# More row buffers for the expert gathers, in place of three quarters of the DMA descriptors' scratch

### What does this kernel compute?

```python
def peer_tokens(xb, w_q, sub_keys, u_tab, v_tab):
    q = (xb @ w_q).reshape(t, PEER_HEADS, 2, PEER_DKEY_HALF)      # 8 heads
    s = jnp.einsum('thpd,hpnd->thpn', q, sub_keys)                # 128 keys in each half
    s1, i1 = lax.top_k(s[:, :, 0], PEER_TOPK)                     # top 16 of each half
    s2, i2 = lax.top_k(s[:, :, 1], PEER_TOPK)
    ...
    idx = jnp.take_along_axis(cidx, sel, axis=-1)                 # 16 of 16384 experts per head
    g = jax.nn.softmax(sc, axis=-1)
    u_sel = jnp.take(u_tab, idx, axis=0)                          # rows of 1024 floats
    hid = jnp.einsum('td,thkd->thk', xb, u_sel)
    a = g * jax.nn.gelu(hid, approximate=False)
    return jnp.einsum('thk,thkd->td', a, jnp.take(v_tab, idx, axis=0))
```

### Which lines change?

The per-partition scratch for DMA descriptors is set to 4096 bytes; it was 16384. The ring of U rows has 8 buffers of 4 KB per partition, one more; the ring of V rows has 10, two more. The order of all stages is the same, as are the gathers and what is computed.

```diff
-NU, NV = 7, 8
+NU, NV = 8, 10
...
-    nc = bacc.Bacc("TRN2", target_bir_lowering=False, num_devices=1)
+    nc = bacc.Bacc("TRN2", target_bir_lowering=False, num_devices=1, dynamic_dma_scratch_size=4096)
```

### What did one profiled run look like?

One profiled execution on the slowest core, in us unless ns is written; L12 is line 12 of the kernel. 1 busy time (PEld: TensorE's weight loads), 2 busy tenths in 40 slices (PEclk: granted clock), 3 DMA queues, 4 the chain that ended last, 5 costly groups with the idle time before them and its releaser, 6 DMA issues.

```text
span 3616.5 us, 28348 instructions
## 1 busy us (share of the span) xinstructions
PE 2438.9 (67%) x8364; PEld 999.6 (28%) x8364; DVE 2348.9 (65%) x5973; ACT 786.7 (22%) x1403; POOL 2133.1 (59%) x2201
## 2 busy tenths in 40 slices
PE   7547748989855467878554588878965455756546
PEld 4313313443411123334111124334331112211111
DVE  1576596557688876565786766555678776654552
ACT  4104112553100022231000131544200111200012
POOL 0265565556666666666666666555666666666661
PEclk9778869988866679989766799987977767887778
DMA  6599999989989999999999999998999999999993
GB/s 234 211 387 380 357 359 350 336 302 347 376 333 354 353 383 412 414 382 399 360 358 350 363 358 403 362 342 299 398 386 338 366 361 361 412 389 371 365 377 131
DMA packets 330209, 1277.02 MB, mean 353 GB/s; under 512 B 37380, under 2 KB 38404, under 8 KB 322760
## 3 DMA queue, kind: packets, MB, share of 16 engines
q0 software_dynamic: 313344, 1140.99, 83.2%
q1 hardware_dynamic: 16712, 134.21, 9.3%
HBM read 1267.45 MB, written 6.82 MB: 352 GB/s over the span
## 4 chain that ended last, share of the span: by engine, by line
PE 30%; DVE 28%; issue 15%; another core or an unknown queue 9%; POOL 7%; DMA 6%; ACT 5%; DVEq 0%; POOLq 0%; ACTq 0%; SPq 0%
DVE urows L1313 11%; PE experts L1615 9%; PE bank L1585 9%; DMA vrows<-in_peer_v,idx_v 4%; POOL urows L902 4%; POOL vrows L902 4%; PE bank L1595 3%; PE att_out L1585 2%; DVE work L1198 2%; DMA urows<-in_peer_u,idx 1%; DVE part L1274 1%; DVE work L1264 1%; DVE diag L1350 1%; DVE work L1268 1%
## 5 line engine op out<-in xcount | busy, mean ns | idle before, releaser
L1615 PE MATMUL experts<-vrows,diag 128*64 128x512 f32 (+1 forms) x3896 | 1220.7, 765 | 824.2 <-DVE diag L1350 329.3
L1313 DVE CUSTOM_DVE_ANT_0 urows<-urows,query 128x1024 f32<-128x1024 f32 x1088 | 1307.7, 1212 | 302.4 <-DMA urows<-in_peer_u,idx 202.8
L902 POOL DMA_INDIRECT urows<-in_peer_u,idx x1024 | 1005.6, 982 | 547.4 <-issue 289.9
L902 POOL DMA_INDIRECT vrows<-in_peer_v,idx_v x910 | 883.9, 971 | 719.5 <-PE experts L1615 347.1
L1615 PEld LDWEIGHTS experts<-vrows,diag 128*64 128x64 f32 (+1 forms) x3896 | 305.8, 165 | 1577.4 <-issue 1197.9
L1585 PE MATMUL bank<-weights,xT 128*128 128x512 f32 (+1 forms) x1008 | 469.7, 618 | 27.2 <-issue 20.7
L1585 PEld LDWEIGHTS bank<-weights,xT 128*128 128x128 f32 (+1 forms) x1008 | 175.8, 181 | 306.0 <-issue 295.8
L1595 PE MATMUL bank<-xT,weights 128*128 128x288 f32 (+2 forms) x688 | 152.2, 379 | 33.6 <-issue 23.4
L958 ACT ACTIVATE work<-bank 128x256 f32<-128x256 f32 (+2 forms) x67 | 29.2, 437 | 642.5 <-PE bank L1809 199.6
L902 POOL DMA_INDIRECT vrows<-in_peer_v,idx x114 | 114.6, 1005 | 75.7 <-PE experts L1615 32.4
L1361 DVE SCALAR_TENSOR_TENSOR h<-vrows,plain,h 128x1024 f32<-128x1024 f32 x114 | 146.3, 1284 | 0.0
(11 more groups left out here) (212 smaller groups left out, 2556.2 us busy)
## 6 DMA issues: line engine op xcount, KB each, us to landing
weights<-in_w_in SPq DMA_DIRECT2D x25, 2048.0 KB
weights<-in_w_out SPq DMA_DIRECT2D x10, 2048.0 KB
weights<-in_w_peer_q SPq DMA_DIRECT2D x10, 2048.0 KB
urows<-in_peer_u,idx POOLq DMA_INDIRECT x1024
weights<-in_w_ple_gate SPq DMA_DIRECT2D x8, 2048.0 KB
vrows<-in_peer_v,idx_v POOLq DMA_INDIRECT x910
weights<-in_w_ple SPq DMA_DIRECT2D x4, 1024.0 KB
weights<-in_sub_keysT SPq DMA_DIRECT2D x5, 512.0 KB
```

The source lines that it names most:

```text
L902: pool.indirect_dma_start(out=rows[:, where, :], out_offset=None, in_=table, in_offset=bass.IndirectOffsetOnAxis(ap=index, axis=0))\
L1313: dve.tensor_tensor_reduce(row, row, query[:, :], 1.0, 0.0, ALU.mult, ALU.add, hid[:, j % 2, k:k + 1]).then_inc(dotted.sem, 1)
L1615: last = pe.matmul(experts[c][HALF * x:HALF * x + wide, :], diag[:, (4 * j + q) % ND, k % QUARTER + x, 0:wide], vrows[:, (n + x) % NV, 512 ...
```

### What were the times without the change?

| what | value |
|---|---|
| time, median of 3 runs | 3350.75 us (3350.59 to 3355.32) |
| the profiled execution, its span | 3616.5 us |
| busy: TensorE, VectorE, ScalarE, GpSimd | 67%, 65%, 22%, 59% of the span |
| bytes moved by DMA | 1277.02 MB, mean 353 GB/s |
| indirect gathers | 2176 |
| the 16 DMA engines' time taken by the gathers' packets | 83.2% of the span |

### What did the forecast say?

The DMA engines were taken as the fullest resource between 300 and 3300 us. Closing a fifth to a quarter of 135 us open saves about 28 us of 3350.75 us, giving 3322 us, range 3275 to 3365.

### Faster or slower?

Run time went down by 0.62%.

The changed kernel takes 3334.14 us (median of 4 runs, 3333.03 to 3339.63) against 3352.67 us for the kernel before, the median of 4 runs as well. The ratio is 0.9938, 95% interval 0.9922 to 0.9953: 18.5 us faster, 0.6%.

What follows compares the result with a forecast made beforehand.

Steps and rivals of the forecast that it cites:

- The direction and the mechanism: Row gathers: GpSimd waits for free row buffers, opening DMA time; three more buffers close part; chance of faster 0.60.
- Where GpSimd's waits lie: GpSimd waiting for TensorE to finish with V rows: 400.7 us in 131 waits, said to come in TensorE's dense work.
- the open DMA time: DMA share missing over six stretches between 300 and 3300 us: 27% of 500 us, about 135 us.
- a fifth to a quarter: Part of the 135 us closed as buffers grow from 15 to 18: 27 to 34 us of the profile.
- most of the waits are hidden: GpSimd's buffer waits: mostly covered by a backlog in the DMA queues; only the open DMA time counts.
- the U buffer is needed beside the V buffers: Gathers issued in order: two V buffers cover some 6.6 us of a stop; the U buffer prevents U stopping first.
- The strongest rival: Gather issue: smaller scratch adds 0.05 us to 2176 issues, 109 us, a third on the path, about 3387 us; slower 0.22.

### Why was the prediction right, and where its size came from?

**The direction and the mechanism held.** The forecast said that row buffers stop GpSimd, that this leaves DMA time open, and that three more buffers close a part of it. The main cause of the 18.5 us is the three buffers: with the scratch cut to 4096 bytes and the buffers left at 7 and 8, the kernel took 3354.01 us, ratio 1.0000 (0.9991 to 1.0009); with two V buffers added the ratio was 0.9972, and with the U buffer as well 0.9938. The consumers show it too. Waits of TensorE and VectorE for gathered rows, with the small scratch and the old buffers, and then with the new ones:

```profile
PE experts L1615 <- DMA vrows<-in_peer_v,idx_v: 465.9, 200, 9.1
```

```profile
DVE urows L1313 <- DMA urows<-in_peer_u,idx: 400.9, 305, 9.3
```

```profile
PE experts L1615 <- DMA vrows<-in_peer_v,idx_v: 431.8, 185, 9.1
```

```profile
DVE urows L1313 <- DMA urows<-in_peer_u,idx: 350.7, 277, 9.9
```

TensorE waits 34 us less and VectorE 50 us less for rows. With 4096 bytes of scratch the sum of these two rows falls with the time of the recorded execution as the rings grow: 926 us at 3366.43 us with 6 and 7 buffers, 867 us at 3353.53 us with 7 and 8, 856 us at 3346.89 us with 8 and 8, 835 us at 3343.84 us with 7 and 10, and 783 us at 3333.65 us with 8 and 10. With 8 and 10 buffers and 1024 bytes it stays low, 799 us at 3329.09 us.

**Where GpSimd's waits lie did not hold as it was said.** The forecast put its 400.7 us of waits for TensorE at TensorE's dense work. By the timelines of that recording TensorE was in dense products for 97 us of them, in the expert sums themselves for 254 us, and idle for the rest. No term of the forecast's sum hangs on this.

**The term that was mis-sized is the open DMA time.** The forecast took 135 us, the sum of what the DMA busy shares lacked of 1.00 from 300 to 3300 us, and let it shrink by a fifth to a quarter, to come to 28 us. The interval of the ratio is 15.8 to 26.2 us, so 28 is too much. Two errors went into the 135 us, and they pull against each other. The recording it was read from is 8% longer than the timed runs (3616.5 against 3350.75 us); in a recording that fits them, of the small scratch with the old buffers, the share is 0.95 in one of the six windows and 1.00 to 1.02 in the others, so that the missing shares sum to 25 us. And a share of 1.00 is not a full one: it stands at 1.02 to 1.03 where the rate is 403 to 408 GB/s, so it hides open time. In bytes, against the steady 409 GB/s of the recordings that fit, these windows have about 320 us open in the long recording and 106 us in the fitting one. That 135 us came as near to 106 as it did is luck.

The fraction came out, but not for the reason given. Over the middle of the two recordings that fit (all but the first 5% and the last 2.5%) the open time in bytes went from 99.6 to 79.4 us, which is 20%. The forecast took a fifth to a quarter because the buffers grow by a fifth. But the gain does not go by the number of buffers: one U buffer more alone brought nothing, and two V buffers more alone 0.28%. That part is luck too.

**That most of the waits are hidden held.** GpSimd's waits for buffers (TensorE plus VectorE) were 496 us in the trace with the small scratch and the old buffers and 443 us in the trace with the new ones, and also 444 us with two V buffers more alone, which had less than half of the gain. Their sum is no measure of the time. The reason that the forecast gave, a backlog in the DMA queues, agrees with the trace: the median gather landed 12.4 us after its issue with the old buffers, where one takes 1.28 us at 409 GB/s.

**That the U buffer is needed beside the V buffers held.** The forecast said that it keeps the U side from stopping first. With two V buffers more and without it, GpSimd's wait for TensorE fell from 360 to 62 us, but its wait for VectorE rose from 126 to 382 us, and over half of the gain was missing. The U buffer alone gave nothing (ratio 0.9998, 0.9989 to 1.0006).

**The strongest rival did not occur.** It was that a smaller scratch holds fewer gathers than the buffers allow, so that each issue takes 0.05 us longer, at 3387 us in all. GpSimd's busy time shows no such term: 2133 us in the kernel before, 2135 us with 4096 bytes and the old buffers, 2142 us in the changed kernel, where 0.05 us on each of 2176 gathers would be 109 us. At 4096 bytes and with the old buffers the scratch costs nothing in the time either (ratio 1.0000), and with 8 and 10 buffers at 1024 bytes, where it does cap what is in flight (median to landing 8.5 us instead of 15.7), the kernel still ran at ratio 0.9952 (0.9935 to 0.9969). GpSimd's idle time moved from waits for buffers (443 to 221 us) to pauses that no engine released (557 to 789 us).

At least half of what the buffers buy is thus not a longer queue in front of the DMA engines, as it stays when the queue is capped: rows can be fetched while their consumer is busy elsewhere, in flight or already landed. That landed rows are the larger part of it is argued from the run with 1024 bytes, not measured for each buffer. Whether more buffers than 18 bring more was not tried.

### What carries over to other kernels?

Before sizing a gain, hold the span of the recording against the timed runs; if they differ by per cents, its idle shares are not those of the kernel. Where DMA is the bound, measure what is open in bytes, as the rate against the best steady rate of the same trace, and hold a busy share against its own value in steady stretches (1.02 to 1.03 here) and not against 1. When one engine issues for two rings in turn, try growing them together: here the one that stopped first decided, and the other stood close behind. The consumers' waits for rows were a better guide to the time here than the sum of the issuer's waits.

### What did the hardware show that I had not expected?

Six or seven gathers of 512 KB in flight were enough: with the landing time cut from 15.7 to 8.5 us in the median, the kernel kept its time, at 409 GB/s in the steady slices of the changed kernel and 400 to 410 in most of those with the capped queue. And most of the descriptors' scratch was free to take in this kernel: 4096 bytes in place of 16384 with 7 and 8 buffers, and 2048 or 1024 in place of 4096 with 8 and 10, made no difference in time that could be measured.
